# Expert inputs by selection matmuls in every MoE step, instead of rows sorted into DRAM

**Trace summary.** How to read it: one execution, slowest core, us unless ns; L and a number is a source line. 1 busy time by engine, 2 the same in 40 slices (tenths; PEclk the granted TensorE clock), 3 DMA queues, 4 the chain that set the end, 5 groups by cost and what they waited for, 6 DMA issues and landing times.

```text
span 644.6 us, 7546 instructions
## 1 busy us (share of the span) xinstructions
PE 576.9 (90%) x2691; PEld 387.9 (60%) x2691; DVE 309.8 (48%) x858; ACT 180.5 (28%) x407; POOL 82.1 (13%) x80
## 2 busy tenths in 40 slices
PE   4999999956969798899978999999999998989993
PEld 3788888845858586688847534434343444435782
DVE  1799888997779899310127003213030303122333
ACT  3212253524574566450113111110111010103313
POOL 3000274620151123020001100000000000000000
PEclk9999999975797699799988999999999999999997
DMA  9999999840252224057951499999999999999101
GB/s 334 416 387 420 420 421 396 145 69 1 98 153 82 98 96 167 16 193 280 426 216 42 155 425 420 422 422 422 420 421 421 423 421 421 419 422 422 56 1 67
DMA packets 30042, 178.18 MB, mean 276 GB/s; under 512 B 3473, under 2 KB 3777, under 8 KB 13505
## 3 DMA queue, kind: packets, MB, share of 16 engines
q1 hardware_dynamic: 25344, 158.41, 60.8%
q0 software_dynamic: 3200, 14.99, 7.5%
q10 hardware_dynamic: 1472, 4.47, 1.8%
HBM read 147.06 MB, written 30.79 MB: 276 GB/s over the span
## 4 chain that ended last, share of the span: by engine, by line
PE 55%; DVE 18%; DMA 17%; ACT 4%; POOL 3%; issue 2%; DVEq 0%; SPq 0%; ACTq 0%; POOLq 0%
DMA ring<-in_w_moe 17%; PE ps L979 11%; PE ps L751 10%; PE ps L885 9%; PE ps L1008 5%; PE ps L1034 4%; DVE cat L1161 3%; DVE prod L1161 3%; PE ps L729 3%; PE ps L1022 2%; DVE xraw_s L1251 2%; PE ps L950 1%; POOL glu L413 1%; PE ps L958 1%; PE ps L766 1%
## 5 line engine op out<-in xcount | busy, mean ns | idle before, releaser
L751 PE MATMUL ps<-u,ring 128*128 128x264 f32 x640 | 151.4, 399 | 0.0
L751 PEld LDWEIGHTS ps<-u,ring 128*128 128x128 f32 x640 | 125.6, 198 | 23.3 <-issue 0.9
L979 PE MATMUL ps<-ring,xraw 128*64 128x512 f32 x512 | 116.8, 596 | 9.6 <-DMA ring<-in_w_moe 8.4
L979 PEld LDWEIGHTS ps<-ring,xraw 128*64 128x64 f32 x512 | 40.0, 137 | 82.0 <-issue 63.4
L1446 DVE TENSOR_TENSOR h<-h,ps 128x264 f32<-128x264 f32 x64 | 27.5, 429 | 74.8 <-PE ps L1022 73.9
L885 PE MATMUL ps<-cat,ring 128*128 128x264 f32 x256 | 60.6, 397 | 2.8 <-DVE cat L1305 2.8
L1008 PE MATMUL ps<-ring,xraw 128*64 128x512 f32 x256 | 59.4, 596 | 2.0 <-ACT xraw L688 2.0
L1440 DVE TENSOR_TENSOR xraw<-xraw,ps 128x512 f32<-128x512 f32 x8 | 5.5, 689 | 115.0 <-PE ps L979 115.0
L885 PEld LDWEIGHTS ps<-cat,ring 128*128 128x128 f32 x256 | 50.2, 197 | 12.2 <-issue 3.2
L1161 DVE SCALAR_TENSOR_TENSOR cat<-glu,prm,cat 128x256 f32<-128x256 f32 x105 | 55.9, 532 | 0.0
L1161 DVE SCALAR_TENSOR_TENSOR prod<-glu,prm,prod 128x256 f32<-128x256 f32 x98 | 53.3, 544 | 0.0
(11 more groups left out here) (248 smaller groups left out, 666.8 us busy)
## 6 DMA issues: line engine op xcount, KB each, us to landing
ring<-in_w_moe SPq DMA_DIRECT2D x96, 1024.0 KB, 21.4
slots<-hst SPq DMA_DIRECT2D x41, 512.0 KB, 10.8
ring<-in_w_in SPq DMA_DIRECT2D x20, 1024.0 KB, 10.6
ring<-in_w_out SPq DMA_DIRECT2D x8, 1024.0 KB, 5.1
ring<-in_state_s POOLq DMA_DIRECT2D x1, 4096.0 KB, 24.0
out_h_s_out<-ring POOLq DMA_DIRECT2D x8, 512.0 KB, 3.7
xbc<-slots ACTq DMA_DIRECT2D x8, 512.0 KB, 7.8
ring<-in_w_pleg SPq DMA_DIRECT2D x4, 1024.0 KB, 25.6
```

The lines of the kernel that those rows point to most:

```text
L751: ins = mm(ps[:, n % (4 if s < NEARLY else 2), 0:T], wv[:, k, q * P:(q + 1) * P], u[:, k, :], start=(k == 0), stop=(k == KD - 1))
L979: ins = mm(ps[e * CAP:(e + 1) * CAP, gu, :], xg[:, 4 * hf + k, e * CAP:(e + 1) * CAP], wv[:, k, :], start=(hf == 0 and k == 0), stop=(hf = ...
```

**Old kernel.**

| | us |
|---|---|
| runs of the kernel before | 646.3, 642.41, 646.18 |
| median | 646.18 |
| the profiled execution | 646.3 |
| span of its profile, first to last instruction | 644.6 |
| mean granted clock of TensorE | 0.943 of 2.4 GHz |
| loop over the experts, from PE's first L979 to its first L1034 | 364.06 to 597.95 |

**Reference program.**

```python
def hier_moe(u, w_rg, b_rg, w_re, b_re, w_gate_e, w_up_e, w_down_e):
    ...
    eid = g_idx * EXPERTS_PER_GROUP + e_idx
    combine = jnp.sum(jax.nn.one_hot(eid, N_EXPERTS, dtype=jnp.float32) * wts[..., None], axis=1).astype(u.dtype)
    out = jnp.zeros_like(t)
    for e in range(N_EXPERTS):
        hdn = jax.nn.silu(t @ w_gate_e[e]) * (t @ w_up_e[e])
        out = out + combine[:, e:e + 1] * (hdn @ w_down_e[e])
    return out.reshape(shp)
```

**Modification.** The detour by DRAM is taken out, and the matmuls that made the first pair's input make the input of every pair. `turn_next` becomes `gather`, with three matmuls per block of features where it had one transpose, and its two parts are blocks 0 and 1 to 7 where they were 0 to 3 and 4 to 7. DVE makes `sel` anew in every step. The zero writes, the clearing of `zeros`, `slot_of`, the scatter, the loads of `xtok` and their waits go. Two new semaphores, `ln_rs` and `grs`, are declared and not used.

```diff
-FILL_AFTER = {n: (1 + 4 * (n - MIXR), min(1 + 4 * (n - MIXR + 1), BLOCKS)) for n in range(MIXR, MIXR + 11)}
...
 SP
-                if n == MIXR:
-                    sp.wait_ge(pool_self, 1)
-                for b in range(*FILL_AFTER.get(n, (0, 0))):
-                    sp.dma_start(slots[b * P:(b + 1) * P, :], zeros).then_inc(slots_zeroed, 16)
...
-            sp.wait_ge(scattered, 16 * 6)
-            sp.wait_ge(xg_psum, 1)
-            sp.dma_start(xtok, slots[P:2 * P, :]).then_inc(xtok_loaded, 16)
...
 POOL
-            g.memset(zeros, 0.0)
...
-            pool.wait_ge(slots_zeroed, 16 * (BLOCKS - 1))
-            pool.wait_ge(utok_ready, 2)
-            pool.wait_ge(utok_last, 1)
-            pool.wait_ge(sel_ready, 2)
-            for t, (_, tn) in enumerate(TOK):
-                for x in range(2):
-                    at = bass.IndirectOffsetOnAxis(slot_of[0:tn, 3 * x + t:3 * x + t + 1], 0)
-                    pool.indirect_dma_start(slots, at, utok[0:tn, t, :], None).then_inc(scattered, 16)
...
 ACT, in the loop
-                act.dma_start(xtok, slots[bass.ds((step + 1) * P, P), :]).then_inc(xtok_loaded, 16)
...
 PE
-            def turn_next(c0, c1):
+            def gather(c0, c1):
 
                 for c in range(c0, c1):
-                    ins = tr(ps[:, 5 + c // 4, (c % 4) * P:(c % 4 + 1) * P], xtok[:, c * P:(c + 1) * P], ident[:, :])
+                    for t, (_, tn) in enumerate(TOK):
+                        ins = mm(ps[:, 5 + c // 4, (c % 4) * P:(c % 4 + 1) * P], utok[0:tn, t, c * P:(c + 1) * P],
+                                 sel[0:tn, t, :], start=(t == 0), stop=(t == 2))
                 if c1 == KD:
                     ins.then_inc(xg_psum, 1)
...
-                pe.wait_ge(xtok_loaded, 16 * step)
-                turn_next(0, 4)
+                pe.wait_ge(sel_ready, step + 1)
+                gather(0, 1)
 
                 pe.wait_ge(hid_ready, step)
                 pe.wait_ge(sc_added[1], 3 * step - 2)
                 for k in range(4):
                     ins = tr(ps[:, 2, k * P:(k + 1) * P], hid[:, k * P:(k + 1) * P], ident[:, :])
                 ins.then_inc(hidt_psum, 1)
-                turn_next(4, KD)
+                gather(1, KD)
...
 DVE
             link(make_sel())
             add_sel().then_inc(sel_ready, 1)
-            v.tensor_copy(slot_of[:, :].rearrange("p (x t n) -> p x t n", x=2, t=3), gs_both).then_inc(sel_ready, 1)
...
                 v.tensor_scalar(gs2, gs2, -2.0 * CAP, None, ALU.add).then_inc(gs_moved, 1)
                 dve.wait_ge(gs_moved, step)
+                dve.wait_ge(xg_psum, step)
+                make_sel().then_inc(sel_half, 1)
+                dve.wait_ge(sel_half, step)
+                add_sel().then_inc(sel_ready, 1)
                 dve.wait_ge(silu_ready, step)
...
-            dve.wait_ge(xtok_loaded, 16 * steps + 16)
```

More of the change, by code:

```diff
@@ L44 @@
 SLOT = 2048
-BLOCKS = PAIRS * MAXQ + 2
 MIXR = 4
@@ L164, in build @@
         nsteps = sb("nsteps", [P, 3], I32)
[L165 to L169, removed]
         pt = btok[:, :, :, :].rearrange("p c g n -> p (c g n)")[:, 0:2 * T].rearrange("p (k n) -> p k n", k=2)
@@ L213, in build @@
         ln_var = sem("ln_var")
+        ln_rs = sem("ln_rs")
         ln_n = sem("ln_n")
@@ L247, in build @@
         gstat = sem("gstat")
+        grs = sem("grs")
         m_out_ready = sem("m_out_ready")
@@ L291, in build @@
         gs_moved = sem("gs_moved")
-        slots_zeroed = sem("slots_zeroed")
-        scattered = sem("scattered")
-        xtok_loaded = sem("xtok_loaded")
+        sel_half = sem("sel_half")
         ple_loaded = [sem(f"ple_loaded{i}") for i in range(4)]
@@ L955, in _ @@
             pe.wait_ge(sel_ready, 1)
[L956 to L960, removed]
+            gather(0, KD)
             pe.wait_ge(routes, 1)
```

**Forecast.** PE and DMA are both nearly full in the expert loop, with PE waiting on weights in later steps; 8 x 6.93 = 55.4 us of PE work less 16.2 of waits gives 646.3 + 39.3 = 685.6 us, range 677 to 692.

**Outcome.** New time over old: 1.0597, so slower.

The changed kernel takes 685.69 us, the median of four runs (684.06 to 685.92), against 645.07 for the kernel before beside it. The ratio is 1.0597, with an interval of 1.0562 to 1.0633: slower by 6%, where 685.6 us had been forecast. Nineteen more executions, taken beside the experiments, have a median of 682.9 us; the median of all 23 is 683.4.

A forecast was written before the change was run, and what follows sets the result against it.

The forecast's parts named there:

- The step of PE: Expert loop: gather plus hid transposes take 8.81 us, 6.93 more per step, so the step goes from 27.06 to 33.99 us.
- What the waits for loads hide: Later loop steps: PE's 16.2 us of waits for weights go, all that added PE work can hide in.
- The threshold: Loop step: no time is lost as long as the gather takes under 3.35 us.
- Rival A: Loop gather: matmuls cost what their columns cost, 5.1 us for 24, so the time is 660.5 us; chance 4%.
- Rival B: Loop steps 5 to 8: added work disappears in weight waits, lighter DMA load makes it faster, 636.3 us; chance 1%.
- Rival C: Loop gathers: TensorE falls to 1.2 GHz and they cost double, 66 us more, 752; chance 1%.
- Rival D: Removed traffic helps the mixer by a few microseconds, or a new DVE wait costs up to 13; 675 to 699, chance 4%.
- Everything before 364 us in its place within a microsecond or two: Ahead of the loop: a sign of being right, nothing there moves by more than a microsecond or two.
- The term in the sum: Zeros, scatter and slot numbers, with other small effects: together nothing, -2 to +2 us.
- The DMA share in the loop: Loop: falls from 1.00 to about 0.88 (29.9/34.0), a sign of being right.

The follow-up runs named there:

- Experiment 3: The kernel before with only the eight xtok transposes per step replaced by the gather's 24 matmuls, all traffic kept: 685.39 us, ratio 1.0605.
- experiment 5: The changed kernel with only four blocks (0 and 5 to 7) gathered in the loop, 12 matmuls: 650.39 us, ratio 1.007.
- the padded kernel: The changed kernel with the third token tile cleared and used with all 128 rows: 657.3 us, ratio 1.0185.
- experiment 6: Two runs of the changed kernel, in the loop's gather: third token tile left out, 646.58 us; 64 instead of 128 moving columns, 716.0 us.
- experiment 4: The changed kernel with only blocks 0 and 7 gathered in the loop, 6 matmuls: 634.67 us, ratio 0.9828.
- experiment 2: The changed kernel with sel made four times in each step instead of once: 682.72 us, ratio 1.058.
- experiment 1: The changed kernel with the clearing of hst by POOL and the 41 zero writes put back: 684.06 us, ratio 1.0602.
- a mixture: The kernel before with padded third tile, blocks 0 to 2 by matmuls with sel, 3 to 7 by rows sorted in DRAM: 638.68 us, ratio 0.9896.

**Why the prediction was right.**

*The step of PE.* 27.06 + 6.93 = 33.99 us was forecast, 34.03 measured (427.63 - 393.60), all of it where the text put it: 8.24 us of gather where 8.26 stood, 0.58 of transposes, and no wait for `hid`, `hidt` or `sel`. It was safe because the kernel before ran the very same row of matmuls once, and its time was taken as a whole. Experiment 3 shows that these matmuls alone make the whole of the longer loop.

*What the waits for loads hide.* 16.2 us was the forecast, and the loop grew by 39.5 against 55.4 - 16.2 = 39.3. The threshold that goes with it, 3.35 us of gather, comes out of experiment 5 at 3.3. The listed waits for `ring` before are only 8.4 us, about half of it. The other half stands in busy time, as rows of the two pages show (kernel before, then after; busy us, mean ns, idle time before):

```profile
L979 PE MATMUL ps<-ring,xraw 128*64 128x512 f32 x512 | 116.8, 596 | 9.6 <-DMA ring<-in_w_moe 8.4
L1008 PE MATMUL ps<-ring,xraw 128*64 128x512 f32 x256 | 59.4, 596 | 2.0 <-ACT xraw L688 2.0
```
```profile
L952 PE MATMUL ps<-ring,xraw 128*64 128x512 f32 x512 | 111.6, 594 | 1.2 <-ACT xraw L655 1.2
L981 PE MATMUL ps<-ring,xraw 128*64 128x512 f32 x256 | 56.7, 595 | 0.0
```

The same matmuls with nearly the same mean duration fill 5.2 + 2.7 = 7.9 us more before. The reading that fits is that a short wait for a load pushes the starts apart while the record ahead still runs, and so doesn't show as idle time: in the eighth step before, the same 32 matmuls of L1008 take 7.81 us where step 2 has 7.09. 8.4 + 7.9 = 16.3 us. So the way by the length of a step, which the prediction took, finds what a list of waits misses.

*Rival A.* The prediction gave the columns' rule 4% and set "0.344 each" against it. As a description of the matmuls that was wrong, though the sum was not touched: 16 of the 24 go at 0.236, a tenth above the 0.213 by columns, and the mixture of 8 and 128 rows is what costs. By the columns alone the time would have been 660.5; the padded kernel, in which no number of rows changes, took 657.3 (with 2.9 us of it won ahead of the loop). Had the mean of 0.344 been used for another number of matmuls, as in the expectation of experiment 6, it would have gone wrong by 15 us. The Trainium skill, TensorE: Matmul & The Clock Gate, section "Step-by-step: what each phase is for", has the throughput as purely the moving columns. The traces agree within 5 to 11% for matmuls with 128 rows and 128 columns (5.37 us for 24, 3.77 for 16, at 0.213 each 5.1 and 3.4), and not for a row in which the number of rows changes.

*Rival B.* What it forecast is seen when the gather is small enough, in experiment 4 (634.67 us against the 636.3 of the text), but the full gather lies on the far side of its point of decision, as forecast.

*Rival C.* The clock stayed at 1.00 in the loop. That it can fall in a gather with PE fully busy, experiment 6 shows, at 64 columns.

*Rival D.* DVE's new waits did not bite, and three times 1.6 us more of its work did not either (experiment 2). Whether the removed traffic helps ahead of the loop is open within the -2 us that the sum had for it: the mean of 23 executions of the changed kernel is 683.2 and that of 63 of the kernel before 645.4, and 37.8 is 1.7 less than the loop grew. With all traffic kept (experiment 3) the difference to the same 645.4 is 39.5, but from four executions with a spread of 2.8 us.

*Where it missed.* "Everything before 364 us in its place within a microsecond or two" failed: the profile after starts its loop at 359.52. The zero writes are not the reason for most of it (experiment 1). What varies is the granted clock ahead of the loop. The term in the sum was 0, -2 to +2, and the spread of single executions is wider, 680.4 to 686.1. That 685.6 meets the median of 685.69 so closely is in part luck: the sum started from the slowest of the four executions of before, the first four of the changed kernel are among its slower ones, and the median of all 23 is 683.4. By the loop alone the error is 0.2 us. The DMA share in the loop was forecast at 0.88 and was 0.83: the sum counted 12 loads for all eight steps, but the first step's were there already; 0.88 x 88/96 for the 84 expert loads and four of `w_pleg` is 0.81.

**What to carry to other kernels.**

Before work is moved from DMA to an engine, work out by how much the engine's own step lies under the step that the transfers set, here 16 us in eight steps, and divide: all above that is paid in full, and here the removed transfers gave nothing back beyond it in the loop. Take the cost of a new row of instructions from the same row elsewhere in the trace, but as a whole: its mean hides what it is made of. In a row of small matmuls of 8 and of 128 rows it is worth trying to give them all the same number of rows. Where two ways of doing a thing load different resources, a mixture can beat both; here it was by 2.2 us in the loop, and 2.9 more came from the padding.

**What the runs showed of the hardware that was not expected.**

- In a row of matmuls with a stationary operand of 128 rows, each place with one or two of 8 rows costs 0.355 to 0.385 us on top (8 and 4 places ahead of the loop, 8 and 5 in it). Zero padding to 128 rows took 24 matmuls of 128 columns from 8.26 to 5.37 us.
- With 64 instead of 128 moving columns in these matmuls the granted clock fell to a mean of 0.72 within a gather in which PE was busy all the time, and the 512-column matmuls behind it took 8.97 instead of 7.02 us (8.29 to 9.85 over the eight steps).
- The time ahead of the loop varies by 4 to 5 us between executions, with the clock: mean clock 0.955 at 680.95 us, 0.947 at 686.11 us for the same kernel.
